# mLSTM head norm: the reciprocal root of the variance by Ln and Exp, with one function table, in front of the weighted keys

### What is the reference?

```python
def head_norm(h, g):
    b, t, nh, dh = h.shape
    hc = h - jnp.mean(h, axis=-1, keepdims=True)
    y = hc * lax.rsqrt(jnp.mean(hc * hc, axis=-1, keepdims=True) + EPS)
    return y.reshape(b, t, nh * dh) * g.astype(F32)
...
        num = jnp.einsum('bhts,bhsv->bhtv', s, vc) + w_inter[..., None] * jnp.einsum('bhvk,bhtk->bhtv', c, qc)
        den = jnp.sum(s, axis=-1) + w_inter * jnp.einsum('bhk,bhtk->bht', n, qc)
        h = num / jnp.maximum(jnp.abs(den), jnp.exp(-m_t))[..., None]
...
    hm = head_norm(hm, p['mlstm_norm']) * o_gate
```

### What was edited?

The square root becomes a logarithm and an exponential with scale -0.5, both on ScalarE; the reciprocal on VectorE goes away. One table set that holds both functions is named before the loop. The two instructions stand in front of the weighted keys, where the root stood behind them. The sample tokens' norm, once in front of the loop, is changed alike.

```diff
--- before.py
+++ after.py
@@ -987,22 +987,28 @@
 
             def deviation(n):
                 act.wait_ge(sem("ml_var"), n + 1)
-                act.activation(hsd, hvar, ACT.Sqrt, bias=epsc[:, 0:1]).then_inc(sem("ml_sd"), 1)
+                act.activation(hsd, hvar, ACT.Ln, bias=epsc[:, 0:1]).then_inc(sem("ml_sd"), 1)
+                act.wait_ge(sem("ml_sd"), n * 2 + 1)
+                act.activation(hrs, hsd, ACT.Exp, scale=-0.5).then_inc(sem("ml_sd"), 1)
 
             def chunk(n, s):
                 if not isinstance(n, int) or n >= 1:
                     raw(n - 1, 1 - s)
                 if not isinstance(n, int) or n + 1 < NC:
                     exponentials(n + 1, 1 - s)
-                    weighted_keys(n + 1, 1 - s)
                 if not isinstance(n, int) or n >= 1:
                     deviation(n - 1)
+                if not isinstance(n, int) or n + 1 < NC:
+                    weighted_keys(n + 1, 1 - s)
                 if not isinstance(n, int) or n + 2 < NC:
                     stage(n + 2)
 
+            act.preload_act_table_set("natural_log_exp_and_others")
             stage(0)
             act.wait_ge(sem("sh_v"), 3)
-            act.activation(scol[:, 3:4], scol[:, 9:10], ACT.Sqrt, bias=epsc[0:HC, 0:1]).then_inc(sem("sg_exp"), 1)
+            act.activation(scol[:, 3:4], scol[:, 9:10], ACT.Ln, bias=epsc[0:HC, 0:1]).then_inc(sem("sg_exp"), 1)
+            act.wait_ge(sem("sg_exp"), 4)
+            act.activation(scol[:, 11:12], scol[:, 3:4], ACT.Exp, scale=-0.5).then_inc(sem("sg_exp"), 1)
             exponentials(0, 0)
             weighted_keys(0, 0)
             stage(1)
@@ -1412,11 +1418,9 @@
                 dve.tensor_tensor(hvar, hvar, hrec, ALU.mult).then_inc(sem("ml_var"), 1)
 
             def normalised(n):
-                dve.wait_ge(sem("ml_sd"), n + 1)
-                dve.reciprocal(hrs, hsd).then_inc(sem("ml_rs"), 1)
-                dve.wait_ge(sem("ml_rs"), n * 2 + 1)
+                dve.wait_ge(sem("ml_sd"), n * 2 + 2)
                 dve.tensor_tensor(hsc, hrs, hrec, ALU.mult).then_inc(sem("ml_rs"), 1)
-                dve.wait_ge(sem("ml_rs"), n * 2 + 2)
+                dve.wait_ge(sem("ml_rs"), n + 1)
                 wait(dve, "ml_ht", n)
                 for h in range(H):
                     w = dve.tensor_scalar(hn[:, h, :], hraw[n % 2][:, h, 0:P], mv[:, h, 0:1], hsc[:, h:h + 1],
@@ -1452,8 +1456,7 @@
             dve.wait_ge(sem("sh_v"), 2)
             dve.bn_aggr(scol[:, 8:10], st6[0:HC, 0, :]).then_inc(sem("sh_v"), 1)
             dve.wait_ge(sem("sh_v"), 3)
-            dve.wait_ge(sem("sg_exp"), 4)
-            step(dve.reciprocal(scol[:, 11:12], scol[:, 3:4]))
+            dve.wait_ge(sem("sg_exp"), 5)
             dve.tensor_scalar(sb3[:, 0, :], bank[3][0:HC, 0:P], scol[:, 8:9], scol[:, 11:12], ALU.subtract, ALU.mult)\
                .then_inc(sem("sh_v"), 1)
             dve.wait_ge(sem("o_gate"), 8)
```

### Where does the old version spend its time?

One profiled execution on the slowest core, in us unless ns is written; L12 is line 12 of the kernel. 1 busy time (PEld: TensorE's weight loads), 2 busy tenths in 40 slices (PEclk: granted clock), 3 DMA queues, 4 the chain that ended last, 5 costly groups with the idle time before them and its releaser, 6 DMA issues.

```text
span 2761.2 us, 42436 instructions
## 1 busy us (share of the span) xinstructions
PE 2650.6 (96%) x16925; PEld 2446.1 (89%) x16925; DVE 1133.2 (41%) x2070; ACT 605.2 (22%) x1308; POOL 802.5 (29%) x433
## 2 busy tenths in 40 slices
PE   8999479999999999999999999998989999999998
PEld 7999466899999999999666667777989999999998
DVE  4446642522222232254545435557562222222224
ACT  3003541200110011021233333442220011101113
POOL 1005500333333333323000000334553333333330
PEclk9999789999999999999999999999999999999999
DMA  3124201211111111111100001883121111111101
GB/s 95 47 70 147 77 25 38 69 47 46 46 46 46 46 46 46 46 46 35 35 4 20 19 0 40 300 281 107 53 62 48 46 46 46 46 46 46 46 30 62
DMA packets 191165, 168.60 MB, mean 61 GB/s; under 512 B 16036, under 2 KB 180134, under 8 KB 186829
## 3 DMA queue, kind: packets, MB, share of 16 engines
q1 hardware_dynamic: 172926, 115.33, 14.0%
q0 software_dynamic: 7584, 41.98, 4.3%
q10 hardware_dynamic: 10551, 9.83, 1.1%
HBM read 157.97 MB, written 9.36 MB: 61 GB/s over the span
## 4 chain that ended last, share of the span: by engine, by line
PE 87%; DVE 6%; issue 3%; ACT 1%; PEld 1%; DMA 0%; POOLq 0%; DVEq 0%; POOL 0%; PEldq 0%; ACTq 0%; SPq 0%
PE psum L1997 26%; PE psum L2013 26%; PE psum L509 9%; PE psum L1835 8%; PE psum L2037 3%; PE psum L2201 3%; PE psum L2291 2%; PE psum L2164 1%; PE psum L2213 1%; PE psum L2236 1%; PE psum L2154 1%; PE psum L2145 1%; DVE Zr L432 1%; DVE G L1422 1%; PE psum L2141 1%
## 5 line engine op out<-in xcount | busy, mean ns | idle before, releaser
L1513 DVE TENSOR_TENSOR X<-psum,X 128x344 f32<-128x344 f32 x384 | 197.7, 516 | 472.6 <-PE psum L2013 472.6
L1997 PE MATMUL psum<-Gr,Mr 128*128 128x344 f32 x1536 | 368.7, 322 | 8.9 <-DVE Zr L432 8.9
L2013 PE MATMUL psum<-Zr 128*128 128x344 f32 x2304 | 365.9, 320 | 1.2 <-DVE X L1513 1.2
L2013 PE MATMUL psum<-Zr,Mr 128*128 128x344 f32 x2304 | 365.7, 320 | 0.0
L1997 PE MATMUL psum<-Gr,Zr 128*128 128x344 f32 x1536 | 365.4, 320 | 0.0
L2013 PEld LDWEIGHTS psum<-Zr 128*128 128x128 f32 x2304 | 363.4, 188 | 1.5 <-DVE X L1513 1.5
L2013 PEld LDWEIGHTS psum<-Zr,Mr 128*128 128x128 f32 x2304 | 363.5, 188 | 0.0
L1037 ACT ACTIVATE Zr<-M 128x344 fp32r<-128x344 f32 x192 | 94.5, 492 | 1180.1 <-DVE M L1501 1180.1
L777 POOL TENSOR_TENSOR Mr<-W,ones 128x1024 fp32r<-128x1024 f32 x72 | 138.4, 1922 | 593.8 <-PE psum L1997 217.0
L777 POOL TENSOR_TENSOR Zr<-W,ones 128x1024 fp32r<-128x1024 f32 x75 | 144.3, 1925 | 516.1 <-PE psum L2013 232.9
L1997 PEld LDWEIGHTS psum<-Gr,Mr 128*128 128x128 f32 x1536 | 267.5, 189 | 9.8 <-DVE Zr L432 9.5
(11 more groups left out here) (366 smaller groups left out, 3585.9 us busy)
## 6 DMA issues: line engine op xcount, KB each, us to landing
W<-in_w_up SPq DMA_DIRECT2D x64, 512.0 KB, 4.0
W<-in_w_down SPq DMA_DIRECT2D x64, 512.0 KB, 3.4
W<-in_w_in SPq DMA_DIRECT2D x26, 512.0 KB, 3.9
W<-in_w_out SPq DMA_DIRECT2D x20, 512.0 KB, 3.8
Z<-in_x_prompt SPq DMA_DIRECT2D x8, 512.0 KB, 7.6
M<-kq_scratch ACTq DMA_DIRECT2D x8, 512.0 KB, 4.7
out_y_p<-Z SPq DMA_DIRECT2D x8, 512.0 KB
M<-decay_scratch SPq DMA_DIRECT2D x6, 512.0 KB, 3.3
```

Of the source, the lines that this page charges most:

```text
L1513: dve.tensor_tensor(x[:, m, blk(b)], bank[v % DBANKS][:, 0:TB], x[:, m, blk(b)], ALU.add)\
L1997: mm = pe.matmul(bank[v % DBANKS][:, 0:TB], w[:, k, :], r[:, k, blk(b)], start=(k == 0 and c == 0), stop=(k == KD - 1 and c == 2))
L2013: mm = pe.matmul(bank[v % DBANKS][:, 0:TB], w[:, k, :], r[:, k, blk(b)], start=(k == 0 and c == 0), stop=(k == KH - 1 and c == 2))
```

### How long did it take before?

| what | value |
|---|---|
| time, median of 3 runs (lowest to highest) | 2758.42 us (2756.7 to 2762.51) |
| span of the profiled execution | 2761.2 us |
| TensorE matmul busy, whole span | 2650.6 us (96%) |
| ScalarE busy, whole span | 605.2 us (22%) |
| VectorE busy, whole span | 1133.2 us (41%) |
| 355.7 to 366.0 us (one steady chunk): PE, VectorE, ScalarE busy | 6.76, 6.62, 7.26 of 10.30 us |
| same stretch: granted TensorE clock | 0.83 |

### Did it help?

The kernel now needs 0.54% less time.

The kernel after takes 2745.62 us (median of 4 runs, 2742.96 to 2747.94), against 2759.4 us (median of 4 runs) for the kernel before beside it. The ratio is 0.9946 with a 95% interval of 0.9932 to 0.996, that is 14.9 us less (11.0 to 18.8). The profiled execution took 2744.51 us, with a span of 2742.7 us.

The account below looks back on a forecast made before the run. A chain across engines was taken to bound the chunk loop, none being full: about 18 us saved, about 2 us off, about 1 us back at the entry, together 17 us, giving 2741 us (range 2735 to 2749).

Parts of the forecast that it names:

- Which chain sets the order: In the loop over eight mLSTM chunks, no engine is full; a chain crossing TensorE, ScalarE and VectorE sets the order.
- Six loads of the root on this path, three microseconds each, less about 2 in all: Chunk loop: scaling of the heads starts 3 us earlier at six loads, about 18 us; TensorE and VectorE limits take 2.
- Ln and Exp at about 0.65 us together: On ScalarE in a steady chunk, the two take about 0.30 + 0.35 us, estimated from the root's 0.31.
- One microsecond back at the loop's entry: At the loop's entry an Exp load lay on the chain; its removal gains about 1 us.
- The new load of the next norm in idle time: Behind the loop, the next norm's square root needs a new table load, which falls in idle time.
- The other side, at 2770 us: Chunk loop: tables still alternate, two loads per chunk before scaling and keys, about 1.7 us more in seven chunks; slower 0.06.
- The sum: Whole kernel: all gains and losses together make it 17 us faster, 0.6%.

### Why was the prediction right, and which terms were off?

The main cause of the gain: before, in five of the loop's rounds (a round is the time from one state update on VectorE to the next), the scaling of the heads on VectorE, and behind it the head transposes that hold up TensorE's next scores, waited for two things that ScalarE did first: the weighted keys (1.15 us, after 0.68 us in which ScalarE waited for the products that they are made from) and the load of the square-root table (1.28 us). The change takes both away. In these rounds, 2 to 6, the scaling starts 0.8 to 1.7 us after the end of the variance in place of 4.2 to 5.4 us, and they become 13.6 us shorter together. Another 2.4 us come from the first round, where by the timeline not the load but VectorE's reciprocal was in the way, and 0.6 us are lost at the loop's entry. The stage with the loop falls from 108.9 to 93.5 us. These 15.5 us are the gain: the kernel is faster by 14.9 us (11.0 to 18.8).

Neither half does it alone. With one table and the pair left behind the weighted keys the stage took 103.0 us and the kernel 2752.3 us; with the square root, its reciprocal and all loads kept, but moved in front of the weighted keys, 100.7 us and 2754.8 us; the kernel before took 2761.88 us beside them. In rounds 2 to 6 the two save 5.1 and 8.7 us, which add up to 13.8 us, against 13.6 us with both. The split rests on the stages, one profiled execution of each kernel. In the time, one table with the pair behind the keys gives a ratio of 0.9967 (0.9953 to 0.9982) and the root in front of them 0.9969 (0.9959 to 0.9978); both intervals overlap that of the whole change, 0.9946 (0.9932 to 0.996).

Point by point:

- **Which chain sets the order** (transposes, scores, keys, load, root, scaling, transposes): right for rounds 2 to 6. Without keys and load in it, the chain takes turns: in one round it goes through TensorE alone from the head transposes to the numerators, in the next through VectorE from the state update to the scaling. That these two become the limit had been foreseen.
- **Six loads of the root on this path, three microseconds each, less about 2 in all because TensorE and VectorE become the limit** (16 us): the size is right for the rounds that the mechanism holds for, the count is not, and the sum came out by luck. Five loads were on the path, and their rounds give 13.6 us, from 1.3 to 4.3 us each (five times 3 less 2 would be 13). In round 1 the load was through at 309.93 us, and ScalarE then waited 1.02 us more for the variance. The timeline of round 1 before:

```profile
308.65 1.28 ACT L990 ACT_TABLE_LOAD   x1
...
310.75 0.16 DVE L1412 TENSOR_TENSOR M<-M 128x4 f32<-128x4 f32 x1
...
310.95 0.30 ACT L990 ACTIVATE M<-M,epsc 128x4 f32<-128x4 f32 x1 [1.02 <-DVE M L1412]
...
312.00 0.16 DVE L1416 RECIPROCAL M<-M 128x4 f32<-128x4 f32 x1
...
312.19 1.10 DVE L1418 TENSOR_TENSOR M<-M 128x4 f32<-128x4 f32 x1
...
313.33 8.30 DVE L1422 TENSOR_SCALAR G<-G,M 128x128 f32<-128x128 f32 x4
```

and after:

```profile
312.97 0.16 DVE L1418 TENSOR_TENSOR M<-M 128x4 f32<-128x4 f32 x1
...
314.21 0.15 DVE L1422 TENSOR_TENSOR M<-M 128x4 f32<-128x4 f32 x1
...
314.40 7.04 DVE L1426 TENSOR_SCALAR G<-G,M 128x128 f32<-128x128 f32 x4
...
315.46 1.92 POOL L733 TENSOR_TENSOR M<-Z 128x1039 f32<-128x1039 f32 x1
...
317.46 6.34 POOL L733 TENSOR_TENSOR M<-M 128x1037 f32<-128x1037 f32 x3
```

The 2.4 us of round 1 go with the reciprocal. Without it the product takes 0.15 us in place of 1.10 us, the scaling starts 1.2 us sooner after the variance, about 1.1 us ahead of GpSimd's pooling sums (L733) and not beside their start, and takes 7.04 us in place of 8.30 us; alone the four scalings take 1.12 us. The three kernels without the reciprocal have 15.1 or 15.2 us in this round, wherever the pair stands, and the two with it 17.6 us. No run takes the reciprocal alone away. GpSimd is part of the unevenness in the other rounds too: after the change the scaling takes from 1.1 us, alone, to 3.1 us there.
- **Ln and Exp at about 0.65 us together:** a little high. They took 0.298 and 0.205 us, and 0.57 us pass from the start of the logarithm to the start of VectorE's product.
- **One microsecond back at the loop's entry:** wrong, and the term that failed. The prediction counted the exponential's load that goes away there (1.28 us, on the chain before) and overlooked where the new load stands. It is the first instruction of ScalarE in the stage, in front of the first keys, which TensorE's first scores wait for. Before, the square root's load at this place came behind the keys, in idle time. The two loads cancel: the second chunk's scores start 10.44 us after GpSimd's first mask addition before, and 10.39 us after. The entry still became 0.6 us longer, and all of that lies between these scores and the numerators, the same matmuls at a lower granted clock, 0.63 in place of 0.69. The windows, before and after (us, then busy us of PE, PEld, DVE, ACT, POOL, PEclk, DMA share, GB/s):

```profile
297.24:303.99 6.75, 6.72 (x41) 6.53 (x41) 0.77 (x2) 3.64 (x12) 0.40 (x1) 0.69 0.00 0
298.84:306.21 7.37, 7.37 (x41) 7.22 (x41) 0.77 (x3) 3.81 (x12) 0.44 (x1) 0.63 0.00 0
```

With the square root moved in front of the keys, and the entry's instructions as before, the entry took 17.9 us, against 17.2 us before, and the same stretch 7.47 us at 0.62: 0.6 us is no more than two executions of the same instructions differ by. With the table named behind the first keys the second chunk's scores start 9.21 us after the mask addition, 1.2 us sooner than in the kernel after, and the entry is 2.0 us shorter, but the stage still took 93.3 us: later rounds gave the time back.
- **The new load of the next norm in idle time:** right. From the first matmul of the output projection, the first matmul of the MLP came after 111.3 us in both executions, and the next long stretch of it after 120.6 us.
- **The other side, at 2770 us, two loads in each chunk because the pair still alternates tables:** did not come. The Trainium skill's "ScalarE: Activation LUTs", section "Table sets: the hidden batching unit", says that one set holds both functions. The trace agrees: no load stands between logarithm and exponential in eight chunks. The separate loads ahead of the loop, where no set was named, are still there in the kernel after.
- **The sum**, 17 us: the median fell by 13.8 us, the ratio says 14.9 us, the stage 15.5 us. The entry accounts for the 1.5 us between 17 and 15.5: 1 us was to come back there, and 0.6 us were lost.

### What carries over to other kernels?

Where two functions of ScalarE alternate and one of them gates another engine, look at what stands between its input and its output: a table load and any work queued ahead of it count alike, and here it paid to take away both. Count a load only where the trace shows that its end is waited for: of the six loads of the root here one was through before the variance. A load that is named by hand is an instruction in ScalarE's queue like any other; look for a point behind the work that another engine is waiting for, where ScalarE idles. Here that brought the second chunk's scores forward by 1.2 us, but in its one run no shorter stage. When an operation of VectorE moves in time, look at what GpSimd does at its new place: here the same four scalings took 1.12 us alone, and 3.13 or 7.04 us beside GpSimd.

### What was not expected of the hardware?

Tiny operations of VectorE are held up beside GpSimd as the large ones are. In the kernel after, a product of 128x4 elements (L1416) that takes 0.16 us alone took 1.99 us beside GpSimd's subtraction in the pooled means. The timeline:

```profile
332.25 2.34 POOL L742 TENSOR_TENSOR Z<-M,Z 128x1024 f32<-128x1024 f32 x1
...
332.62 1.99 DVE L1416 TENSOR_TENSOR M<-M 128x4 f32<-128x4 f32 x1
```

The state update, which reads one operand from PSUM, keeps its 1.11 to 1.13 us beside GpSimd and away from it: with the square root moved forward, one ran wholly inside GpSimd's mask addition and took 1.12 us.
